# Summing the merged signal in PSUM and moving the sample token's last sum into the last tile

## What was changed

The merged prompt rows no longer go to an SBUF tensor: VectorE adds branch B's part in place in `conv_sum`, and both the high and the low part are made from there. The sample's part of branch A (`part_s`) moves to PSUM, and so does the layer norm's reciprocal (`rstd`). The sample's last sum (`sum_sample(5)`) is issued inside the last `out` tile, its residual is added ahead of that tile's eviction, and its squares and their sum over the channel tiles are made by ScalarE in one instruction. The square root for the sample comes before the scaling of the first output half. The residual rows and the gain are loaded after the last weights. The order of some high parts and of the sample's fourth sum changes with it.

```diff
-        merged, tap_sum = sb("merged", K, OWN), sb("tap_sum", K, OWN)
+        tap_sum = sb("tap_sum", K, OWN)
+        part_s = stat_bank[:, 448:448 + K]
+        def merged_blocks(pair):
+            return conv_sum[:, 2 * OWN * pair:2 * OWN * (pair + 1)].rearrange("p (k t) -> p k t", k=2)
...
-                if i == 43:
+                if i == 47:
                     sp.wait_ge(convb_step, TAPS_B * K)
...
-                act.wait_ge(merged_ready, pair + 1)
-                A.activation(st_z[:, js, :], merged[:, js, :], ACT.Copy).then_inc(m_high, 1)
+                act.wait_ge(merged_ready, max(pair + 1, 2))
+                A.activation(st_z[:, js, :], merged_blocks(pair), ACT.Copy).then_inc(m_high, 1)
...
-                          ("pa", 0): (14, 15), ("pb", 3): (16,), ("pa", 1): (17, 18, 19), ("pb", 4): (20,), ("pb", 5): (21,)}
+                          ("pa", 0): (14, 15), ("pb", 2): (16,), ("pb", 3): (17,), ("pa", 1): (18, 19), ("pb", 4): (20,), ("pb", 5): (21,)}
...
+                if (kind, j) == ("pb", 3):
+                    merged_high(0)
+                    merged_high(1)
...
-                if kind == "pb" and j % 2:
+                if (kind, j) in (("pb", K - 3), ("pb", K - 1)):
                     merged_high(j // 2)
...
+            act.wait_ge(h_s_ready, QUARTERS)
+            A.activation(sq_s[:, :], h_s[:, :], ACT.Square, accum_out=ms_s[:, :]).then_inc(s_squared, 1)
             wait_emptied(act, AT["out", 1])
...
+            act.wait_ge(s_summed, 1)
+            A.activation(root_s[:, :], stat[0][:, 0:1], ACT.Sqrt, bias=eps[:, 0:1]).then_inc(s_root, 1)
             act.wait_ge(h_rinv, 1)
...
-            act.wait_ge(s_mean, 1)
-            A.activation(root_s[:, :], ms_s[:, :], ACT.Sqrt, bias=eps[:, 0:1]).then_inc(s_root, 1)
...
-                V.tensor_tensor(merged[:, js, :], conv_sum[:, OWN * js.start:OWN * js.stop].rearrange("p (k t) -> p k t", k=2),
-                                mix_b[:, js, 0:OWN], ALU.add).then_inc(merged_ready, 1)
+                V.tensor_tensor(merged_blocks(pair), merged_blocks(pair), mix_b[:, js, 0:OWN], ALU.add).then_inc(merged_ready, 1)
...
-                dve.wait_ge(m_high, pair + 1)
-                V.tensor_tensor(st_z_low[:, js, :], merged[:, js, :], st_z[:, js, :].bitcast(F32), ALU.subtract).then_inc(m_low, 1)
+                dve.wait_ge(m_high, max(pair + 1, 2))
+                V.tensor_tensor(st_z_low[:, js, :], merged_blocks(pair), st_z[:, js, :].bitcast(F32), ALU.subtract).then_inc(m_low, 1)
...
-                    if j == PER:
-                        part_sample(1)
                     if j == PER + 1:
+                        part_sample(1)
                         merge(2)
...
-            for half in range(2):
-                empty(AT["out", half])
+            empty(AT["out", 0])
             dve.wait_ge(sample_summed, 6)
             for s in range(QUARTERS):
                 V.tensor_tensor(quarter(h_s, s, slice(0, K)), sample_quarter(4, s, 2), x[SQ * s:SQ * (s + 1), :, TZ - 1], ALU.add)\
                     .then_inc(h_s_ready, 1)
-            dve.wait_ge(h_s_ready, QUARTERS)
-            V.tensor_tensor(sq_s[:, :], h_s[:, :], h_s[:, :], ALU.mult).then_inc(s_squared, 1)
+            empty(AT["out", 1])
             dve.wait_ge(h_root, 1)
             V.reciprocal(rinv_h[:, :], root_h[:, :]).then_inc(h_rinv, 1)
-            dve.wait_ge(s_summed, 1)
-            V.tensor_reduce(ms_s[:, :], stat[0][:, 0:K], AX.X, ALU.add).then_inc(s_mean, 1)
...
                     if k == K - KQ - 1 and (kind, half) == ("out", 1):
-                        pe.wait_ge(part_s_ready, 2 * QUARTERS)
+                        pe.wait_ge(merged_s_ready, 4)
                         sum_sample(4)
+                    if k == K - 2 and (kind, half) == ("out", 1):
+                        sum_sample(5)
...
-                if (kind, j) == ("pb", 3):
-                    pe.wait_ge(part_s_ready, QUARTERS)
-                    sum_sample(3)
                 if (kind, j) == ("pb", PER + 1):
+                    pe.wait_ge(merged_s_ready, 2)
+                    sum_sample(3)
                     turn(1)
...
-            sum_sample(5)
             pe.wait_ge(s_squared, 1)
-            T.matmul(stat[0][:, 0:K], ones[:, :], sq_s[:, :], start=True, stop=True).then_inc(s_summed, 1)
+            T.matmul(stat[0][:, 0:1], ones[:, :], ms_s[:, :], start=True, stop=True).then_inc(s_summed, 1)
```

More of the change, by code:

```diff
@@ L98, in program @@
         mix_b, mix_a = sb("mix_b", K, TS), sb("mix_a", D)
-        merged, tap_sum = sb("merged", K, OWN), sb("tap_sum", K, OWN)
+        tap_sum = sb("tap_sum", K, OWN)
         tap_prod = [sq[:, :, 0:OWN], gate_a[:, :, 0:OWN]]
         dot_turned, dot_part = sb("dot_turned", CW), sb("dot_part", 2, SQS)
-        mix_as, part_s, merged_s = sb("mix_as", K), sb("part_s", K), sb("merged_s", K)
+        mix_as, merged_s = sb("mix_as", K), sb("merged_s", K)
         def flat(a, n=D):
@@ L115, in program @@
         root, rinv = sb("root", TZ), sb("rinv", TZ)
-        std, rstd = sb("std", TS), sb("rstd", TS)
+        std = sb("std", TS)
         root_h, rinv_h, h_squares, eps_h = sb("root_h", 1), sb("rinv_h", 1), sb("h_squares", 2), sb("eps_h", 1)
@@ L158, in program @@
             sem("tail_loaded"), sem("h_squared"), sem("eps_h_ready"), sem("h_root"), sem("h_rinv"), sem("hg_ready"), sem("y_ready"), sem("y0_ready"))
-        h_s_ready, s_squared, s_summed, s_mean, s_root, s_rinv, hg_s_ready, y_s_ready = (
-            sem("h_s_ready"), sem("s_squared"), sem("s_summed"), sem("s_mean"), sem("s_root"), sem("s_rinv"), sem("hg_s_ready"), sem("y_s_ready"))
+        h_s_ready, s_squared, s_summed, s_root, s_rinv, hg_s_ready, y_s_ready = (
+            sem("h_s_ready"), sem("s_squared"), sem("s_summed"), sem("s_root"), sem("s_rinv"), sem("hg_s_ready"), sem("y_s_ready"))
         state_ready, state_stored, y_stored = sem("state_ready"), sem("state_stored"), sem("y_stored")
@@ L620, in normalise @@
             def normalise():
+                rstd = conv_sum[:, 0:TS]
                 dve.wait_ge(std_ready, 1)
-                V.reciprocal(rstd[:, :], std[:, :]).then_inc(rstd_ready, 1)
+                V.reciprocal(rstd, std[:, :]).then_inc(rstd_ready, 1)
                 dve.wait_ge(rstd_ready, 1)
@@ L708, in _ @@
                 if kind == "pb" and j >= PER:
-                    if j == PER:
+                    if j == PER + 1:
                         part_sample(1)
-                    if j == PER + 1:
                         merge(2)
@@ L845, in _ @@
                     turn(0)
-                if (kind, j) == ("pb", 3):
-                    pe.wait_ge(part_s_ready, QUARTERS)
+                if (kind, j) == ("pb", PER + 1):
+                    pe.wait_ge(merged_s_ready, 2)
                     sum_sample(3)
-                if (kind, j) == ("pb", PER + 1):
                     turn(1)
```

## What the kernel has to compute

```python
z = rmsnorm(h, norm_g)
a_val, a_glu, a_gate, b_h, b_c, b_b, b_gate, m_a, m_b = split(z @ w_in)   # 9 x 1024 columns
c_a = layernorm(causal_dwconv31(a_val * sigmoid(a_glu)) + conv_a_b)
y_a = silu(c_a) * silu(a_gate)
y_b = b_b * causal_dwconv3(b_c * b_h) * silu(b_gate)
merged = sigmoid(m_a) * (y_a @ w_pa) + sigmoid(m_b) * (y_b @ w_pb)
h = h + merged @ w_out
y = rmsnorm(h, final_norm_g)
```

## Baseline

| | us |
|---|---|
| median of 2 runs (191.56 and 192.11) | 191.83 |
| the profiled execution, its own time | 190.85 |
| its span, slowest core (the others from 185.5) | 188.8 |
| PE busy | 179.7 (95%) |
| DVE busy | 141.6 (75%) |
| ACT busy | 84.0 (44%) |
| POOL busy | 89.3 (47%) |

### Its profile

One profiled execution on the slowest core, in us unless ns is written; L12 is line 12 of the kernel. 1 busy time (PEld: TensorE's weight loads), 2 busy tenths in 40 slices (PEclk: granted clock), 3 DMA queues, 4 the chain that ended last, 5 costly groups with the idle time before them and its releaser, 6 DMA issues.

```text
span 188.8 us, 3604 instructions; the slowest of 8 cores (185.5 to 188.8 us)
## 1 busy us (share of the span) xinstructions
PE 179.7 (95%) x1354; PEld 172.4 (91%) x1354; DVE 141.6 (75%) x348; ACT 84.0 (44%) x198; POOL 89.3 (47%) x67
## 2 busy tenths in 40 slices
PE   7699999999999999999999999999999999999970
PEld 7699999999999999999999999799898898996750
DVE  0527189678999999996437994899929647899973
ACT  3204103591993685200152987566336506611332
POOL 5000000283266484030210597997843965995840
PEclk9969999999999999999999999999999999999997
DMA  5999999999999999999999999999999999800003
GB/s 146 263 312 312 333 349 345 334 349 342 328 342 344 333 331 352 337 345 326 325 302 311 323 295 335 279 316 323 321 307 321 318 337 330 321 0 0 0 3 112
DMA packets 8513, 53.35 MB, mean 282 GB/s; under 512 B 1072, under 2 KB 1328, under 8 KB 2608
## 3 DMA queue, kind: packets, MB, share of 16 engines
q1 hardware_dynamic: 8208, 52.59, 85.0%
q10 hardware_dynamic: 288, 0.52, 0.7%
HBM read 52.32 MB, written 0.79 MB: 281 GB/s over the span
## 4 chain that ended last, share of the span: by engine, by line
PE 87%; DVE 4%; DMA 4%; issue 2%; ACT 1%; ACTq 0%; SPq 0%; DVEq 0%
PE bank L772 70%; PE bank L789 16%; DMA ring<-w_first 4%; DVE merged_s L552 1%; DVE st_z_low L558 1%; DVE dot_bank L577 0%; DVE conv_sum L574 0%; ACT sq L436 0%; ACT z L441 0%; PE stat L755 0%; DVE z L539 0%; DVE mix_b L533 0%; PE stat L800 0%; DVE conv_sum L577 0%; DVE part_s L597 0%
## 5 line engine op out<-in xcount | busy, mean ns | idle before, releaser
L772 PE MATMUL bank<-z,ring 128*128 128x129 f32 (+2 forms) x960 | 112.9, 279 | 0.0
L772 PEld LDWEIGHTS bank<-z,ring 128*128 128x128 f32 x960 | 112.3, 190 | 0.0
L280 POOL TENSOR_TENSOR w_low<-ring,w_high 128x1024 fp32r<-128x1024 f32 x24 | 58.9, 2483 | 25.1 <-ACT w_high L344 25.1
L485 DVE SCALAR_TENSOR_TENSOR conv_sum<-ua,cst,conv_sum 128x128 f32<-128x128 f32 x160 | 42.8, 345 | 0.0
L291 POOL TENSOR_TENSOR tap_sum<-tap_sum,gate_a 128x512 f32<-128x512 f32 x10 | 12.1, 1208 | 40.5 <-ACT gate_a L373 39.7
L344 ACT ACTIVATE w_high<-ring 128x1024 fp32r<-128x1024 f32 x24 | 24.3, 1050 | 4.8 <-DMA ring<-w_halves 3.7
L772 PE MATMUL bank<-gate_b,ring 128*128 128x129 f32 x128 | 15.2, 275 | 0.0
L772 PEld LDWEIGHTS bank<-gate_b,ring 128*128 128x128 f32 x128 | 14.8, 191 | 0.2
L789 PE MATMUL bank<-w_high,st_z 128*128 128x512 f32 x32 | 13.1, 411 | 0.8 <-DVE st_z_low L558 0.8
L291 POOL TENSOR_TENSOR tap_sum<-tap_sum,sq 128x512 f32<-128x512 f32 x8 | 10.7, 1344 | 6.1 <-ACT sq L373 5.7
L373 ACT ACTIVATE gate_a<-ua,cst 128x128 f32<-128x128 f32 x40 | 13.1, 391 | 0.3 <-POOL tap_sum L291 0.2
(11 more groups left out here) (127 smaller groups left out, 195.4 us busy)
## 6 DMA issues: line engine op xcount, KB each, us to landing
ring<-w_halves SPq DMA_DIRECT2D x46, 1024.0 KB, 11.0
ring<-w_first SPq DMA_DIRECT2D x4, 512.0 KB, 9.1
x<-x_t SPq DMA_DIRECT2D x1, 640.0 KB, 6.1
bh<-tail_in SPq DMA_DIRECT2D x1, 512.0 KB, 8.4
ub<-tail_in SPq DMA_DIRECT2D x1, 512.0 KB, 9.8
state_t<-state ACTq DMA_DIRECT2D x1, 256.0 KB, 8.9
y_t<-z ACTq DMA_DIRECT2D x1, 256.0 KB, 2.5
y_t<-z SPq DMA_DIRECT2D x1, 256.0 KB, 2.7
```

Source lines behind the costliest of these rows:

```text
L280: G.tensor_tensor(w_low[:, n % PARTS, :, :], raw(n), w_high[:, n % PARTS, :, :].bitcast(F32), ALU.subtract)\
L485: V.scalar_tensor_tensor(out=out, in0=u, scalar=const(j, C_WA + i), in1=acc, op0=ALU.mult, op1=ALU.add).then_inc(conv_step, 1)
L772: last = T.matmul(psum(t), plain(c, q)[:, k, :], src[:, k, src.shape[2] - width(t):], start=(k == 0), stop=(k == K - 1))
```

## Measured

Faster: a run takes 0.78% less time than it did.

The changed kernel takes 190.68 us (median of 19 runs), against 191.85 us for the kernel before (18 runs). The ratio is 0.9922, with a 95% interval from 0.990 to 0.9945, or 1.5 us less. Runs in which the cores of a die ran at a lower granted clock are left out of the ratio, but not of the medians.

The account below looks back on a forecast made before the run. The prediction took TensorE to bound the kernel (busy 95% of the span) and summed -0.8 + 0.3 + 0.2 - 0.7 = -1.0 us, to 190.8 us, from 189.6 to 191.9.

Parts of the forecast that it names:

- The wait of TensorE for VectorE: First output tile: a two-column VectorE addition shrinks from 2.35 to about 0.2 us, removing TensorE's 0.79 us idle; minus 0.8 us.
- The sample's chain at the end: Tail: the sample's root no longer waits for ScalarE to scale the first half, so the reciprocal comes sooner; minus 0.7 us.
- the sum inside the last tile: Last output tile: matmuls of the sample's last sum now stand before the last eviction; plus 0.3 us.
- the eviction behind the four additions: Tail: four residual additions, 0.73 us together, come ahead of the last eviction, partly beside three matmuls; plus 0.2 us.
- The strongest way to the other side: Last tile: late low parts and the sample's final reduction stop TensorE, and the eviction queues behind the additions; about 193.0 us.
- loading the residual rows last: Loads: the last weights only land sooner; TensorE waits for none, and the rows are wanted after the last products; no term.

## Looking back

### Why the time was forecast well and its parts were not

The forecast was 190.8 us, and 190.68 us was measured, but the closeness is in part luck: two of its parts were wrong and nearly cancelled, a gain at the end that did not come, and one in TensorE's pace that was not foreseen. The measured gain of 1.5 us has two causes of about equal size. VectorE no longer waits for GpSimd, so that TensorE no longer waits for VectorE (0.9 us in the mean over the cores); and the stationary rows of the split matmuls came to lie at another place in SBUF, where these matmuls follow one another 2.5% faster (0.8 us). The new end costs 0.2 us.

**The wait of TensorE for VectorE: right, and larger on other cores.** The prediction said that an addition with both inputs in SBUF took 2.35 us because GpSimd was at work, that it would shrink to 0.2 us with its input in PSUM, and that TensorE's 0.79 us of waiting would go. It shrank to 0.15 us, and the wait went. The idle of 0.79 us understated what the wait cost: that core's `out` tiles took 12.78 us before, against 11.66 us on cores without a wait there. That the place of these operands is the cause is shown: with the merged sum, the sample's part and the layer norm's reciprocal put back into SBUF and all else as changed, the long operations came back, TensorE's two stages took 1.44 us longer than in the changed kernel, with waits for VectorE, and the kernel took 0.9994 of the time before, although its matmuls kept the faster pace. Before, on the slowest core, GpSimd's row beside that addition is

```profile
167.60 2.36 POOL L280 TENSOR_TENSOR w_low<-ring,w_high 128x1024 fp32r<-128x1024 f32 x1
```

so the addition began 0.02 us after it and ended 0.01 us after it: it had waited for all of it. In the kernel before, 20 of VectorE's additions for the sample and subtractions for the low parts, on all eight cores together, took 0.6 us or more from the `pa` tiles on. Every one of them began during such a piece of GpSimd's and ended 0.02 to 0.03 us (additions) or 0.28 to 0.29 us (subtractions) after it. The Trainium skill, "SBUF — State Buffer", section "Who interferes with whom", says that a VectorE instruction with two SBUF inputs contends with a GpSimd instruction that reads SBUF; the trace agrees, with 2.35 us beside 0.15 us for the same operation.

Only the slowest core was read for the prediction. Others lost more, at a place that it had not looked at. What TensorE waited for on core 0 of the kernel before:

```profile
PE conv_sum L810 <- DVE mix_a L536: 1.7, 1, 1.7
```

VectorE, late from two such operations, emptied the `pa` tile late, and TensorE's turn of these rows waited. Three cores lost 0.6 to 1.7 us so, two others 0.8 us at the `out` tile. Which operation is held up differs from core to core, with where GpSimd's 2.4 us pieces fall.

**The pace of the split matmuls: not foreseen, about half of the gain.** The prediction had no term for it, as no line of the diff speaks of it. The 512-column matmuls came 0.2276 instead of 0.2334 us after one another, 0.8 us over the kernel's 144. The cause is shown from both sides: 64 unused bytes in front of their stationary rows put the changed kernel back to 0.2334 us and to 0.9961 of the time before, and padding alone took the kernel before to 0.2283 us and 0.9936. Neither padding moved the matmuls' other input.

**The sample's chain at the end: the step that failed.** The prediction counted 0.7 us for the sample's root, which no longer waits for the scaling of the first half. The last store was indeed issued 0.39 instead of 1.10 us behind the large one. But it landed 2.7 instead of 1.8 us after its issue, 0.2 us behind the large store as before, so the end of the span did not move: the tail is 6.29 us after and 6.32 us before. So the tail hangs on the large store, and ahead of that on the eviction, squares, root and scaling of the second half. On the slowest cores the large store was issued 2.82 instead of 2.95 us after the last matmul's end, but landed 2.9 instead of 2.7 us after its issue; why it took longer stays open. With the old end put back into the changed kernel the tail was 6.28 us and the kernel took 0.9872 of the time before, so the new end gained nothing. Beside the last store's issue, its landing should have been read too.

**What the move costs: about right for the sum, nothing for the eviction.** For the sum inside the last tile the prediction counted 0.3 us; it is 0.24 us (11.64 us for the `out` tiles with it, 11.40 us when the old end was put back). It counted 0.2 us for the eviction behind the four additions; they ended just before the last matmul did, and the eviction ended 0.73 us after that matmul in both kernels. The strongest way to the other side, TensorE stopped in the tile by the sample's last reduction, did not come: that reduction ended at 179.6 us, 1.3 us ahead of its matmul.

**The sum as measured.** In the mean over the cores of one profiled execution each: pace -0.84 us, waits -0.89 us, the sum in the last tile +0.24 us, tail -0.03 us; together -1.52 us. The ratio of 0.9922, which is of the slowest cores, gives -1.5 us. The waits are not read but left over: from the first `pa` matmul to the end of the last `out` matmul 1.23 us were gained, of which 96 x 0.006 us of pace is taken off, and the 0.24 us is put back. So this term includes whatever the new order of the lists does; the sums in PSUM with the old order were not tried.

In the changed kernel no matmul waited for weights other than the first ones, so loading the residual rows last did TensorE no harm; whether it did any good was not tried alone.

### What to carry to other kernels

When a change adds or removes a tensor, compare the pace of matmuls that it does not touch: a shift of 64 bytes in what is allocated behind it moved this kernel by 0.4%, as much as the rest of the change. If a VectorE operation of two columns takes as long as a piece of GpSimd's work beside it and ends with it, suspect that it waits for GpSimd; here, moving one of its inputs to PSUM ended that (2.35 to 0.15 us). Before a chain at the end of a kernel is shortened, look at the landings of the last stores: the one that is issued last is not always the one that sets the end.

### What was not expected of the hardware

The distance between 512-column matmuls depends on where their stationary operand starts in SBUF: 0.2334 us where it starts 64 bytes past a multiple of 256 bytes (the kernel before, and the changed one with 64 bytes of padding), 0.2276 and 0.2283 us where it starts on a multiple of 256 (the changed kernel, and the kernel before with padding). The weight loads' own duration does not show it: 0.19 us before and after. Only these two remainders were tried, and only with rows of 512 bytes, so the exact rule stays open.

A store of 4 KB behind one of 256 KB on the same queue, with another of 256 KB on ScalarE's queue at the same time, landed 0.2 us after it on most cores (0.4 us at most), whether it was issued 0.39 or 1.10 us behind it.
